# Inverse of the delta rule laid out over four quarters of the TensorE array, and feed-forward waits moved

### Which function is being tuned?

```python
def gated_delta_chunkwise(q, k, v, g, beta, s0):       # chunks of 64 tokens, 8 chunks, 4 heads, run for 2 directions
    gcs = jnp.cumsum(g, axis=-1)
    decay = jnp.exp(jnp.where(incl, gcs[..., :, None] - gcs[..., None, :], -jnp.inf))
    kb = k * beta[..., None]
    a_mat = jnp.where(strict, jnp.einsum('bnhid,bnhjd->bnhij', kb, k) * decay, 0.0)
    rhs = jnp.concatenate([v * beta[..., None], kb * jnp.exp(gcs)[..., None]], axis=-1)
    sol = lax.linalg.triangular_solve(a_mat + jnp.eye(GDN_CHUNK), rhs, left_side=True, lower=True, unit_diagonal=True)
    u, w = sol[..., :dv], sol[..., dv:]
    ...                                                 # then a scan over the chunks with a 64x64 state per head

def swiglu(h, w1, w3, w2):
    return (jax.nn.silu(h @ w1) * (h @ w3)) @ w2
```

### Which lines change?

The two directions of a chunk pair are laid out so that the four products (direction, chunk) fall on the four quarters of the array. P1 reads rows of one half and writes the other, T is updated back the same way. TT is no longer updated by a product of its own in levels 1 to 4; it is obtained by turning T with the identity (`turned_inverse`), level 5 updates TT alone. Decays are formed twice, once in the layout of A and once in that of the attention. GpSimd handles 128x512 a mask; its scaling of the right-hand sides moves, v ahead of the inversion and k behind it. In the feed-forward, VectorE forms half of the modulated activations, the first four products are reordered, and the weight sums of the first block of the second half move behind the first half's combining.

```diff
+    down, up = (np.stack([in_chunk(m) for m in ms], 1) for ms in (lv, [m.T for m in lv]))
+    put("level0", np.where(r[:, None, None] < CHUNK, down, up))
+    put("level1", np.where(r[:, None, None] < CHUNK, up, down))
...
+        QUARTERS = ((0, 0), (1, 0), (0, 1), (1, 1))
+
+        def rows_at(d, c):
+
+
+            half = c ^ d
+            return slice(half * CHUNK, half * CHUNK + CHUNK)
+
+        def rows_to(c):
+            return slice(c * CHUNK, c * CHUNK + CHUNK)
+
+        def at_block(buf, d, c, t, h):
+
+            at = t * 512 + c * 256 + h * CHUNK
+            return buf[rows_at(d, c), at:at + CHUNK]
+
+        def to_block(buf, d, c, t, h):
+
+            at = t * 512 + (c ^ d) * 256 + h * CHUNK
+            return buf[rows_to(c), at:at + CHUNK]
...
+                    for name, place in (("decA", lambda d, c: (rows_at(d, c), c)),
+                                        ("decAtt", lambda d, c: (rows_to(c), d))):
+                        key = (name, l, t)
+                        o = product(key, R8)
+                        for h in range(4):
+                            for dd, c in QUARTERS if name == "decA" else ((0, 0), (0, 1), (1, 0), (1, 1)):
+                                rows, block_at = place(dd, c)
+                                at, col = 16 * dd + 4 * t + h, block_at * 256 + h * CHUNK
+                                ins = mm(o[rows, col:col + CHUNK], gl[:, at:at + 1].to_broadcast([P, CHUNK]),
+                                         const(f"incl{dd}")[:, CHUNKS[c]])
+                        ins.then_inc(*filled(key))
...
+                    keys = [("kk", l, t, p) for p in range(2)]
+                    o = [product(key, R8) for key in keys]
+                    for i in range(2):
+                        for d, c in QUARTERS:
+                            ts = slice(t * P + c * CHUNK, t * P + (c + 1) * CHUNK)
+                            at = c * P + i * CHUNK
+                            for p in range(2):
+                                hp = slice(p * HD, p * HD + HD)
+                                ins = mm(o[p][rows_at(d, c), at:at + CHUNK], qkT[hp, 2 + i, ts],
+                                         gK(d, t)[hp, i * P + c * CHUNK:i * P + (c + 1) * CHUNK])
+                                if (i, d, c) == (1, 1, 1):
+                                    ins.then_inc(*filled(keys[p]))
...
+                    key = ("T0", l, t)
+                    o = product(key, R8)
+                    for h in range(4):
+                        for d, c in QUARTERS:
+                            at = c * 256 + h * CHUNK
+                            ins = mm(o[rows_at(d, c), at:at + CHUNK], at_block(bX, d, c, t, h), eye[rows_at(d, c), :])
+                    ins.then_inc(*filled(key))
+
+                def turned_inverse(v, t):
+                    keys = [("TT", l, v, t, b) for b in range(2)]
+                    o = [product(key, R8) for key in keys]
+                    for h in range(4):
+                        for d, c in QUARTERS:
+                            b = c ^ d
+                            ins = mm(o[b][rows_to(c), h * CHUNK:(h + 1) * CHUNK], at_block(bT, d, c, t, h),
+                                     eye[rows_at(d, c), :])
+                            if h == 3 and c:
+                                ins.then_inc(*filled(keys[b]))
+
+                for t in range(TT):
+                    pe.wait_ge(*drained(("T0", l, t)))
+                    turned_inverse(0, t)
...
+                for v in range(1, 6):
+                    for t in range(TT):
+                        pe.wait_ge(*when("NT", (l, v, t)))
+                        if v > 1:
+                            for c in range(2):
+                                pe.wait_ge(*drained(("T", l, v - 1, t, c)))
+                        keys = [("P1", l, v, t, b) for b in range(2)]
+                        o = [product(key, R8) for key in keys]
                         for h in range(4):
-                            for cs in CHUNKS:
-                                ins = mm(o[cs, at + h * CHUNK:at + (h + 1) * CHUNK], head(a, h)[cs, :], b(h)[cs, :])
-                    ins.then_inc(*filled(key))
-
-                def heads(x):
-                    return lambda h: head(x, h)
-
-                for t, d in BOTH:
-                    pe.wait_ge(*when("TT_first", (l, d, t)))
-                    by_chunk(("T0", l, d, t), ((0, gTT(d, t), lambda h: const("eye")),))
-                for v in range(1, 6):
-                    for t, d in BOTH:
-                        pe.wait_ge(*when("NT", (l, d, v, t)))
-                        pe.wait_ge(*drained(("TB", l, d, v - 1, t) if v > 1 else ("T0", l, d, t)))
-                        by_chunk(("P1", l, d, v, t), ((0, grp(gNT[d], t, 256), heads(gT(d, t))),))
+                            for d, c in QUARTERS:
+                                b = c ^ d
+                                ins = mm(o[b][rows_to(c), h * CHUNK:(h + 1) * CHUNK], at_block(bNT, d, c, t, h),
+                                         at_block(bT, d, c, t, h))
+                                if h == 3 and c:
+                                    ins.then_inc(*filled(keys[b]))
                     if l == 0 and v < 5:
                         ada(1)
-                    for t, d in BOTH:
-                        pe.wait_ge(*drained(("P1", l, d, v, t)))
-                        p1 = grp(gP1[d], t, 256)
-                        by_chunk(("TB", l, d, v, t), ((0, gTT(d, t), heads(p1)), (256, p1, heads(gTT(d, t))))[v == 5:])
+                    for t in range(TT):
+                        for b in range(2):
+                            pe.wait_ge(*drained(("P1", l, v, t, b)))
+                            pe.wait_ge(*drained(("TT", l, min(v, 5) - 1, t, b)))
+                        if v == 5:
+                            key = ("TT", l, 5, t)
+                            o = product(key, R8)
+                            for h in range(4):
+                                for d, c in QUARTERS:
+                                    at = (c ^ d) * 256 + h * CHUNK
+                                    ins = mm(o[rows_to(c), at:at + CHUNK], to_block(bP1, d, c, t, h),
+                                             to_block(bTT, d, c, t, h))
+                            ins.then_inc(*filled(key))
+                            continue
+                        keys = [("T", l, v, t, c) for c in range(2)]
+                        o = [product(key, R8) for key in keys]
+                        for h in range(4):
+                            for d, c in QUARTERS:
+                                ins = mm(o[c][rows_at(d, c), h * CHUNK:(h + 1) * CHUNK], to_block(bTT, d, c, t, h),
+                                         to_block(bP1, d, c, t, h))
+                                if h == 3 and d:
+                                    ins.then_inc(*filled(keys[c]))
                     if l == 0 and v < 5:
                         ada(1)
+                    for t in range(TT if v < 5 else 0):
+                        for c in range(2):
+                            pe.wait_ge(*drained(("T", l, v, t, c)))
+                        turned_inverse(v, t)
...
+                            for w1 in ((0, 1) if u == (0, 0) else () if u == (0, 1) else (w,)):
+                                for h, a in enumerate((a11, a12)):
+                                    if f == 0:
+                                        pe.wait_ge(*when("mod", (1, 4 * h + 3)))
+                                    quarter((f"h{h + 1}", (f, w1)), a, xblock(h, 0), w1)
...
+                            if f == 0:
+                                pe.wait_ge(*when("mod_late", (1, DT - 1)))
...
-                        step(fn(hT[:, k, 0:CTX], hT[:, k, 0:CTX], ACT.Identity,
-                                bias=mod[:, k, 1:2], scale=mod[:, DT + k, 1:2]))
+                        ins = fn(hT[:, k, 0:CTX], hT[:, k, 0:CTX], ACT.Identity,
+                                 bias=mod[:, k, 1:2], scale=mod[:, DT + k, 1:2])
+                        if n == 1:
+                            ins.then_inc(*mark("mod", (n, k)))
+                            continue
+                        step(ins)
...
                 for v in range(1, 6):
-                    for t, d in BOTH:
-                        copy_out(("P1", l, d, v, t), grp(gP1[d], t, 256), 256)
+                    for t in range(TT):
+                        for b in range(2):
+                            copy_out(("P1", l, v, t, b), grp(bP1, 2 * t + b, 256), 256)
+                    for t in range(TT if v < 5 else 0):
+                        copy_out(("TT", l, v, t, 0), grp(bTT, 2 * t, 256), 256)
...
+                if n == 1:
+                    mod = modv[0][:, 24:40, 0:1]
+                    for k in range(DT):
+                        v.tensor_scalar(hT[:, k, CTX:TOK], hT[:, k, CTX:TOK], mod[:, DT + k, :], mod[:, k, :],
+                                        ALU.mult, ALU.add).then_inc(*mark("mod_late", (n, k)))
...
```

(139 more changed lines are left out.)

143 lines of the change are left out of this document (46 added, 97 removed).

### Where does the old version spend its time?

The page is one execution under the profiler, slowest core; times in us unless marked ns, Lnnn a source line. Parts: engine busy times, 40 slices in busy tenths (PEclk is TensorE's granted clock), DMA queues, the critical chain, the costliest instruction groups (busy, mean ns, idle before and its releaser), DMA issues.

```text
span 2321.6 us, 61078 instructions
## 1 busy us (share of the span) xinstructions
PE 2145.0 (92%) x28103; PEld 1442.5 (62%) x28103; DVE 579.9 (25%) x1300; ACT 346.2 (15%) x758; POOL 341.3 (15%) x345
## 2 busy tenths in 40 slices
PE   6998889889979999899799799999999999999985
PEld 3545558538854786466588666666766666666743
DVE  2144553334430341225554400010010101010012
ACT  3104442111000000212532200000000000000001
POOL 1914254000000000194381000000000000000000
PEclk9999999999989999999999799999999999999987
DMA  8222364441222223032000799999899999988895
GB/s 312 101 81 73 126 238 138 157 145 54 92 73 73 73 73 110 0 109 73 1 4 3 279 385 357 403 408 391 287 344 368 347 380 345 391 291 300 275 367 212
DMA packets 173050, 478.22 MB, mean 206 GB/s; under 512 B 11018, under 2 KB 35962, under 8 KB 172666
## 3 DMA queue, kind: packets, MB, share of 16 engines
q1 hardware_dynamic: 170064, 473.95, 55.6%
q10 hardware_dynamic: 2730, 0.34, 0.1%
HBM read 473.21 MB, written 1.05 MB: 204 GB/s over the span
## 4 chain that ended last, share of the span: by engine, by line
PE 45%; DMA 2%; DVE 1%; issue 1%; ACT 1%; SPq 0%; DVEq 0%; ACTq 0%
PE bank L610 43%; DMA ring<-in_moe_w_dram 2%; PE bank L613 2%; SPq L579 0%; DVE ring L2069 0%; ACT hT L1401 0%; ACT ring L1401 0%; DVE hT L1816 0%; ACT L1401 0%; DVE hT L1798 0%; DVE work L1798 0%; DVE ring L2063 0%; DVE small L2014 0%; ACT small L1401 0%; DVE xT L2145 0%
## 5 line engine op out<-in xcount | busy, mean ns | idle before, releaser
L610 PE MATMUL bank<-ring,hT 128*32 128x256 f32 (+2 forms) x12032 | 621.0, 354 | 24.0 <-DMA ring<-in_moe_w_dram 13.5
L610 PEld LDWEIGHTS bank<-ring,hT 128*32 128x32 f32 (+1 forms) x12032 | 405.4, 112 | 229.6 <-issue 27.9
L610 PE MATMUL bank<-hT,ring 128*128 128x256 f32 (+1 forms) x1392 | 436.0, 471 | 16.1 <-issue 9.1
L610 PE MATMUL bank<-ring 64*64 64x64 f32 (+5 forms) x5376 | 368.1, 259 | 32.1 <-ACT ring L1401 15.9
L610 PEld LDWEIGHTS bank<-hT,ring 128*128 128x128 f32 x1392 | 266.5, 194 | 172.2 <-issue 141.1
L610 PEld LDWEIGHTS bank<-ring 64*64 64x64 f32 (+3 forms) x5376 | 306.4, 147 | 86.6 <-issue 51.4
L610 PE MATMUL bank<-ring,gates 128*32 128x256 f32 x5152 | 291.4, 384 | 9.5 <-DMA ring<-in_moe_w_dram 8.0
L610 PEld LDWEIGHTS bank<-ring,gates 128*32 128x32 f32 x5152 | 177.1, 111 | 114.9 <-DMA ring<-in_moe_w_dram 11.2
L1401 ACT ACTIVATE gates<-bank 128x512 f32<-128x512 f32 (+3 forms) x130 | 57.2, 492 | 1020.5 <-PE bank L613 605.7
L2412 DVE TENSOR_TENSOR gates<-gates,bank 128x512 f32<-128x512 f32 (+3 forms) x50 | 27.5, 580 | 664.9 <-PE bank L610 664.9
L610 PE MATMUL bank<-work,ring 128*128 128x512 f32 x352 | 154.1, 600 | 16.6 <-DVE work L2180 16.6
(11 more groups left out here) (199 smaller groups left out, 1263.3 us busy)
## 6 DMA issues: line engine op xcount, KB each, us to landing
ring<-in_moe_w_dram SPq DMA_DIRECT2D x336, 1024.0 KB, 7.8
ring<-in_ada_w_dram SPq DMA_DIRECT2D x24, 2048.0 KB, 8.6
ring<-in_ffn_w_dram SPq DMA_DIRECT2D x23, 1024.0 KB, 7.9
ring<-in_w_in_dram SPq DMA_DIRECT2D x10, 2048.0 KB, 8.3
ring<-in_ffn_w_dram SPq DMA_DIRECT2D x5, 2048.0 KB, 7.7
ring<-in_w_out_dram SPq DMA_DIRECT2D x4, 2048.0 KB, 7.7
ring<-in_w_in_dram SPq DMA_DIRECT2D x2, 1024.0 KB, 16.5
table<-const_table SPq DMA_DIRECT2D x1, 1890.0 KB, 12.1
```

The lines of the kernel that those rows point to most:

```text
L610: return nc.tensor.matmul(o, w, x, start=start, stop=stop)
```

### How fast was the old version?

| | |
|---|---|
| time, median of 3 runs | 2326.3 us (2319.77 to 2328.13) |
| the profiled execution's own time | 2323.43 us |
| its span in the trace | 2321.6 us |
| TensorE matmul busy | 2145.0 us (92%), 28103 instructions |
| TensorE weight load busy | 1442.5 us (62%) |
| VectorE / ScalarE / GpSimd busy | 579.9 / 346.2 / 341.3 us |
| 64x64 products between ring tiles (64 rows, 64 columns of the array) | 5376 matmul instructions, mean 259 ns, weight loads mean 147 ns |
| GpSimd level masks, L2528, 128x256 | 96, mean 758 ns |
| mean granted TensorE clock | 0.963 |

### Did it help?

The edit hardly moved the run time (-0.32%).

The kernel after takes 2317.66 us (median of 18 runs, 2310.67 to 2326.13) against 2326.12 us before (18 runs); the ratio is 0.9968, 95% interval 0.9957 to 0.9979, so 8.5 us are gained where 52 us were forecast. The profiled execution spans 2317.9 us.

The account below looks back on a forecast made before the run. TensorE was taken to bound both stages; 17 us a layer from the inversion, 34 us for both, plus 18 us from feed-forward waits gave 52 us, so 2274 us, range 2254 to 2296 us.

Parts of the forecast that it names:

- A level takes 5.6 us on four quarters, 6 to 6.5 us with the chain.: Inversion, each level: 384 instructions on four quarters take 5.6 us where 11.5 us stood; the chain makes it 6 to 6.5.
- the chain: Inversion, through a level: product, ScalarE copy, product, VectorE subtraction, turning; with GpSimd's masks it makes a level 6 to 6.5 us.
- The 21 us and 2 us a layer: Inversion, gain per layer: four levels give back about 21 us, level 5 about 2 us.
- The extra turning and decays cost 2 and 4.8 us a layer, partly hidden.: Per layer: turning the first inverse costs 2 us, 128 more decay instructions 4.8 us, partly hidden under the exponentials.
- 34 us for both layers.: Inversion with its added turning and decays: net gain 17 us a layer, 34 us for both.
- The gap ahead of the down-projection falls to about 1 us: 15 us.: Feed-forward: moving VectorE's weight sums behind the combinings cuts TensorE's 16.35 us idle to about 1 us, gaining 15 us.
- About 3 us before the up-projection.: Feed-forward, TensorE's 8.89 us idle: shared modulation and two products brought forward gain about 3 us.
- At half the time per instruction the supply of instructions sets the pace, and the extra work adds 14 us: Inversion rival: supply or chain keeps levels at 11.5 us, feed-forward gap only moves, 2340 us; slower by over 0.5% given 0.015.
- the 0.5% that was given 0.035: Whole kernel: chance 0.035 of ending within 0.5% of the time before; faster by over 0.5% had 0.95.

### Why was the prediction wrong?

The main cause of the measured outcome: TensorE's instructions reach it in blocks of 16.4 KB, about 125 matmuls with their weight loads, and in the inversion on four quarters the blocks come 4.0 us apart (14 in 56 us). Two quarters of the array took 3.84 us for 128 matmuls, so the old inversion already used its blocks nearly as fast as they can come (13 in 52.1 us). Four quarters use a block up in 2.3 us and then mostly wait for 1.4 to 2.1 us. What remained of the change in the inversion were its extra instructions: with 192 matmuls more in layer 0 and 224 in layer 1 the two stretches grew by 7.0 and 6.5 us. The feed-forward gave 22 us; with that part alone the kernel took 2303.44 us, with both 2317.66, against 2326.12 before.

Point by point:

- "A level takes 5.6 us on four quarters, 6 to 6.5 us with the chain." This step failed and made the miss. The 14.6 ns were read from groups of 16 matmuls, far shorter than a block. Over whole levels the change needs 48.4 us for four (1179.32 to 1227.76), 12.1 us each, where 384 matmuls at 30 ns gave 11.5. The 21 us and 2 us a layer that it should give back did not come. It was neither TensorE's time nor the chain: issuing each turning of the inverse twice, with nothing more for the other engines, took 2352.69 us, 35 us more, although 1280 matmuls at 14.6 ns are 19 us; and turning by half as many matmuls that each stream twice the columns, so that the engine works longer, took 2302.44 us, 15 us less (as fast as without any of the inversion's change; its copies are also fewer and wider).
- "The extra turning and decays cost 2 and 4.8 us a layer, partly hidden." At a supply of 128 matmuls in 3.85 us the 224 more of layer 1 come to 6.7 us (an estimate from these two numbers), and layer 1 grew by 6.5 us. The size was nearly right; no gain stood against it.
- "34 us for both layers." It was minus 13.5 us. In layer 0 loads of weights come on top: three breaks of 4.3 to 4.6 us come with 2 MB loads in flight, where a block's transfer starts 3.9 to 4.2 us after TensorE began on the block before. With the conditioning products and their loads moved out of levels 1 to 4 no break there passes 2.1 us; the four levels take 50.7 instead of 58.9 us, of which the 8.5 us of moved engine work may be a part.
- "The gap ahead of the down-projection falls to about 1 us: 15 us." It fell from 16.35 to 0.73 us. The stretch from the up-projection on shrank by 13.2 us, as 2 us of waiting appeared in the first block of the up-projection, behind ScalarE (1.64 us) and VectorE (0.34 us).
- "About 3 us before the up-projection." It was 5.8 us: ScalarE's half of the modulation took 4.72 us instead of 7.97, and TensorE started ahead of its end. Some 2.5 us more came between the first and the second down-projection (206.6 to 204.1 us); their cause is not shown.
- "At half the time per instruction the supply of instructions sets the pace, and the extra work adds 14 us": named as the strongest way to end slower, this is what happened in the inversion, nearly to the size. It came with a feed-forward that gained nothing; as that gave 22 us, the whole still ended 8.5 us faster, within the 0.5% that was given 0.035. The sum itself took nothing for the supply, though the old trace had short breaks under "issue" of up to 2.2 us in these very stages, 7.1 us in layer 0, and the page of the profile counted the instruction queue's packets.

The Trainium skill, "Runtime: NRT & Kernel Launch", section on instruction fetch mechanics, says that an engine's instructions are refilled in 16 KiB blocks of 256, that the next is fetched while the current one runs, and that the cost of crossing a boundary is mostly hidden. The trace agrees on the block (16.4 KB, a break each 123 to 125 matmuls) and on the next one being fetched meanwhile (its packet starts 1.3 to 1.7 us after TensorE has run on, and the engine works for 2.3 us). On the hiding it agrees for two quarters of the array, with no break in 1773 matmuls, and not for four, where 24.8 us of 106.3 are breaks. The measurement decides. The Trainium skill, "TensorEngine Tiling (Array Packing)", overview, has a 64x64 tiling run four independent tiles; within a block the trace agrees, with under 20 ns a matmul against 30.

The 4 us of a block are 1.3 to 1.7 us from TensorE's running on to the start of the next packet, 0.9 to 1.4 us for the packet, and 1.2 to 1.6 us from its landing to TensorE's running on again. What stays open is why a packet starts no sooner, why a load in flight delays it to about 4 us, and whether the interval would be the same for other instructions.

### What carries over to other kernels?

Before small matmuls are packed more densely, hold their pace against the supply of instructions. Here a block of about 125 matmuls came each 3.8 to 4.0 us (17 in 65 us, 14 in 56 us), and 128 matmuls on two quarters already took 3.84 us; so faster matmuls gave nothing back, and fewer of them did, although each worked longer. The count of packets alone does not tell, as it was the same while TensorE ran without a break. What told was a wait under "issue" that came back after each 123 to 125 matmuls, whatever the stage, and that was longest with a load of data in flight. A pace read from a row of 16 is a burst, and should be checked on a row longer than a block.

### What did the runs show of the hardware?

- Blocks of instructions of 16.4 KB arrived 4.0 us apart while no data moved, although a block's own transfer was 1.1 us. Each of 15 breaks in layer 1 ended 1.2 to 1.6 us after such a packet had landed.
- 2 MB loads at about 400 GB/s held up the start of a block's transfer: it came 3.9 to 4.2 us after TensorE had begun on the block before instead of 1.3 to 2.0, with breaks of 4.3 to 4.6 us. The transfer itself still took 1.0 to 1.1 us.
- Matmuls of 128 rows by 64 columns streaming 128 columns took 3.71 us for 64, 58 ns each, in a row without a break at a granted clock of 1.00.
- The granted clock did little to the pace in layer 1 of the kernel after: three blocks took 12.1 us where it was 0.72 (1187.39 to 1199.48 us), 4.0 us each, and seven took 26.9 us where it was 1.00 (1199.48 to 1226.36 us), 3.8 us each. Over layer 0's stretch it was 0.92 after and 0.99 before; what that cost there is not shown.
